# Six of the eight gate products at the end of the kernel move from VectorE to GpSimd

### What is the reference?

```python
def rms_norm(x, g):
    y = xf * lax.rsqrt(jnp.mean(xf * xf, axis=-1, keepdims=True) + EPS)
    return y * g
...
f = channel_mixer(a, w_ff1[layer], w_ff2[layer])   # square(relu(a @ w1)) @ w2
h = h + mod[5] * rms_norm(f, g[3])                 # mod[5] * g[3] is the gate row
```

### What was edited?

GpSimd gets the six in-place products of tiles 0, 1 and 2, each after the squares of its half. VectorE keeps the eight additions, the roots, the residual sums and the two products of tile 3. It waits for GpSimd before each residual of tiles 0 to 2, and its order changes: the residual of tile 2 comes ahead of the products of tile 3 and ahead of the last addition, and each product of tile 3 follows its own addition or the sum ahead of it.

```diff
+        s_pgated = sem("last_output_gated")
...
+            pool.wait_ge(s_grow, GATE_MOVED["post11"])
+            for t, half in last_halves(NTL)[:6]:
+                a = slice(512 * half, 512 * half + 512)
+                pool.wait_ge(s_sq, sq_index["post11", t, half] + 1)
+                pool.tensor_tensor(xn[:, t, a], xn[:, t, a], gate[:, 0, a],
+                                   ALU.mult).then_inc(s_pgated, 1)
...
                 post = "post11"
-                columns = lambda t, half: gate_columns_of(post, t, 512 * half, 512, half)
                 settled = lambda: dve.wait_ge(s_gated, gated[0])
+                by_pool = lambda n: dve.wait_ge(s_pgated, n)
                 add(0, 0)
                 add(1, 0)
-                columns(0, 0)
                 add(0, 1)
-                columns(1, 0)
                 add(1, 1)
-                columns(0, 1)
-                columns(1, 1)
                 post_root(post, 0, 2)
                 add(2, 0)
+                by_pool(3)
+                residual(post, 0)
+                by_pool(4)
+                residual(post, 1)
+                add(2, 1)
+                post_root(post, 2, 1)
+                add(3, 0)
+                by_pool(6)
+                residual(post, 2)
+                gate_aside(post, 3, 0, f2_last + 7)
+                add(3, 1)
+                gate_aside(post, 3, 1, f2_last + 8)
+                post_root(post, 3, 1)
                 settled()
-                residual(post, 0)
-                add(2, 1)
-                residual(post, 1)
-                columns(2, 0)
-                columns(2, 1)
-                add(3, 0)
-                post_root(post, 2, 1)
-                add(3, 1)
-                gate_aside(post, 3, 0, f2_last + 7)
-                gate_aside(post, 3, 1, f2_last + 8)
-                settled()
-                residual(post, 2)
-                post_root(post, 3, 1)
                 residual(post, 3, gated_last)
```

### Where does the old version spend its time?

One profiled execution on the slowest core, in us unless ns is written; L12 is line 12 of the kernel. 1 busy time (PEld: TensorE's weight loads), 2 busy tenths in 40 slices (PEclk: granted clock), 3 DMA queues, 4 the chain that ended last, 5 costly groups with the idle time before them and its releaser, 6 DMA issues. The chain is left out here.

```text
span 1604.1 us, 24867 instructions
## 1 busy us (share of the span) xinstructions
PE 1551.0 (97%) x9368; PEld 1347.5 (84%) x9368; DVE 1271.6 (79%) x2029; ACT 843.0 (53%) x1509; POOL 156.8 (10%) x171
## 2 busy tenths in 40 slices
PE   7999999999899999999999999999999899999997
PEld 4999888878679999998888877988878778888886
DVE  5889778776679888879989688876784778777778
ACT  5443366766366545555444575326674655444452
POOL 1000176332000000000000000003440000000000
PEclk9999999999899999999999999999999999999999
DMA  9533522002614565579964724443023132233221
GB/s 358 190 134 110 164 55 55 11 20 112 236 39 171 204 218 201 206 255 338 320 214 84 158 72 145 171 158 105 7 80 140 55 130 105 106 105 118 105 79 53
DMA packets 70486, 224.13 MB, mean 140 GB/s; under 512 B 14560, under 2 KB 33888, under 8 KB 55520
## 3 DMA queue, kind: packets, MB, share of 16 engines
q1 hardware_dynamic: 55872, 219.37, 39.6%
q10 hardware_dynamic: 14496, 3.18, 1.2%
HBM read 184.48 MB, written 27.30 MB: 132 GB/s over the span
## 5 line engine op out<-in xcount | busy, mean ns | idle before, releaser
L1439 PE MATMUL ps<-whi,ahi 128*128 128x256 f32 (+1 forms) x496 | 149.0, 300 | 1.9 <-DVE alo L4054 1.6
L1441 PE MATMUL ps<-whi,alo 128*128 128x256 f32 (+1 forms) x496 | 147.1, 297 | 0.0
L1440 PE MATMUL ps<-wlo,ahi 128*128 128x256 f32 (+1 forms) x496 | 147.1, 297 | 0.0
L1441 PE MATMUL ps<-ahi,wlo 128*128 128x512 f32 (+2 forms) x368 | 138.7, 377 | 0.0
L1804 PE MATMUL ps<-whi,tok_hi 128*128 128x512 f32 x336 | 130.9, 390 | 0.4 <-DVE tok_lo L3670 0.4
L1804 PE MATMUL ps<-whi,tok_lo 128*128 128x512 f32 x336 | 130.8, 389 | 0.0
L1804 PE MATMUL ps<-wlo,tok_hi 128*128 128x512 f32 x336 | 130.7, 389 | 0.0
L1439 PE MATMUL ps<-ahi,whi 128*128 128x512 f32 (+1 forms) x336 | 128.4, 382 | 2.3 <-DVE wlo L2940 1.9
L1440 PE MATMUL ps<-alo,whi 128*128 128x512 f32 (+1 forms) x336 | 127.7, 380 | 0.0
L2648 ACT ACTIVATE whi<-down_land 128x1024 fp32r<-128x1024 f32 x56 | 59.3, 1059 | 98.8 <-PE ps L1804 86.2
L3347 DVE SCALAR_TENSOR_TENSOR ada_junk<-mod_raw,silu_rows 128x1024 bf16<-128x1024 f32 x80 | 97.7, 1221 | 14.9 <-DMA mod_raw<-in_w_ada_t 12.0
(11 more groups left out here) (352 smaller groups left out, 4308.9 us busy)
## 6 DMA issues: line engine op xcount, KB each, us to landing
raw<-in_w_ff SPq DMA_DIRECT2D x48, 1024.0 KB, 4.8
tok_in<-token_rows SPq DMA_DIRECT2D x56, 384.0 KB, 4.0
mod_raw<-in_w_ada_t SPq DMA_DIRECT2D x16, 1024.0 KB, 6.7
down_land<-in_w_ff SPq DMA_DIRECT2D x32, 512.0 KB, 5.8
token_rows<-hs SPq DMA_DIRECT2D x40, 384.0 KB, 3.4
raw<-in_w_ada_t SPq DMA_DIRECT2D x12, 1024.0 KB, 4.9
mod_raw<-in_w_ada_t SPq DMA_DIRECT2D x24, 512.0 KB, 5.5
raw<-in_w_in_odd SPq DMA_DIRECT2D x9, 1024.0 KB, 4.9
```

What stands on the lines that cost most here:

```text
L1439: pe.matmul(dst, lhs[0], rhs[0], start=first, stop=False)
L1440: pe.matmul(dst, lhs[0], rhs[1], start=False, stop=False)
L1441: return pe.matmul(dst, lhs[1], rhs[0], start=False, stop=last)
```

### How long did it take before?

| | us |
|---|---|
| median of 3 runs (lowest, highest) | 1607.05 (1605.93, 1608.2) |
| the profiled execution | 1605.87 |
| its span in the trace | 1604.1 |
| TensorE busy | 1551.0 (97%) |
| VectorE busy | 1271.6 (79%) |
| ScalarE busy | 843.0 (53%) |
| GpSimd busy | 156.8 (10%) |

### What did the forecast say?

TensorE was to set the pace until about 1595.2 us, then VectorE's path to the last store. At best 1.5 us less there, taken as a 1.3 us gain, gave 1605.8 us, range 1604.3 to 1607.5.

### Did it help?

New time over old: 1.0014, so close to no change.

The kernel got slower: 1608.78 us (median of 20 runs, 1607.06 to 1610.29) against 1606.43 us before in the same sessions (median of 20 runs, 1604.91 to 1608.2). The ratio is 1.0014, 95% interval 1.0008 to 1.0020; the medians are 2.35 us apart. The profiled execution took 1607.97 us, its span 1606.2 us.

A forecast was written before the change was run, and what follows sets the result against it.

The forecast's parts named there:

- The path behind TensorE gets at most 1.5 us shorter: After TensorE's end: last addition, square sum, root and residual of tile 3, ending near 1599.4 to 1599.5 instead of 1601.02 us.
- A product of 512 columns takes GpSimd 1.2 to 1.3 us, and six fit by about 1593.2 us: GpSimd's moved products: length estimated from its 768-column addition of 1.82 us; six fit between 1583 and about 1593.2 us.
- VectorE's order finishes about 0.3 us late for the last addition: Ahead of the last addition: root of tile 2 waiting for squares, then addition, residual and product, about 0.3 us late.
- GpSimd at half speed beside a busy VectorE: Slower case: 2.55 us a product, sixth at about 1598.3, time 1610.2 us; chance of over 0.2% slower 0.04.
- 4 us leave VectorE, no gain by itself: Six products of 0.69 us leave VectorE ahead of TensorE's end, only making room to reorder work before the last addition.

### Why was the prediction wrong?

The prediction forecast 1605.8 us, a gain of 1.3; the kernel took 1608.78 us, 2.35 us more than before. The main cause is that operations of VectorE with two inputs in SBUF, and one other, that start while a product of GpSimd runs do not finish before that product: four of them took 3.70 us longer in all, and all of it fell ahead of the last addition. With GpSimd's products and the waits for them left out, the same four were back at their lengths, and the kernel took 1605.31 us; with the products made into a spare buffer that nobody waits for, it took 1609.7 us in the same session. That the time stayed within 0.2% of before, which the prediction gave 0.92, bears out nothing of its account: the direction was wrong, and each variant tried stayed within 0.2% as well.

- **The path behind TensorE gets at most 1.5 us shorter: right.** From the start of the last addition to the end of the last residual the trace has 4.04 us after and 5.69 before, 1.65 us less. The residual of tile 2 and the first product of tile 3 are off it.
- **A product of 512 columns takes GpSimd 1.2 to 1.3 us, and six fit by about 1593.2 us: right in the length, late in the end.** Five took 1.27 to 1.30 us, and one took 1.51, which started under a residual. The sixth ended at 1595.98, since the addition ahead of its squares came 2.98 us later, counted from the first addition, than with GpSimd's products left out (11.78 against 8.80 us). No wait of VectorE for GpSimd came of it: with the products put into a spare buffer and the waits left out, the last addition started 3.96 us behind TensorE's end, against 3.95 with them.
- **VectorE's order finishes about 0.3 us late for the last addition: the step that failed.** The prediction added up VectorE's lengths from the trace before, as if they would hold beside a busy GpSimd, and put the holding up of VectorE at nothing without a reason. With GpSimd's products left out the last addition did start 0.23 us behind TensorE's end. With the products running it started 3.95 us behind it. The difference, 3.72 us, is the stretch of four operations: 0.16 to 1.06 us and 0.17 to 1.22 us in the root of tiles 0 and 1, 1.28 to 2.31 us in the second of their two residuals, 0.22 to 0.94 us in the root of tile 2.
- **GpSimd at half speed beside a busy VectorE as the way to a slower kernel, 1610.2 us: right that the two engines meet, wrong in who pays.** Back to back, GpSimd's products took 1.28 to 1.30 us, not 2.55, and VectorE waited, up to 1.05 us for an operation of two columns. Only the product that started under a residual was itself longer, by 0.2 us.
- **4 us leave VectorE, no gain by itself: true of the end, but the account had another entry.** Counted from TensorE's end to the end of the span, the new order with VectorE's own products is 0.38 us longer than before; taking the products away from it is worth 1.90 us, and letting GpSimd run them costs 3.73 us, which leaves the 2.21 us between the two kernels' traces. More was lost than came free.

It could have been read in the trace before, near the opening, where GpSimd scales two tiles from SBUF. Rows of the kernel before, GpSimd first, then VectorE (start, us, engine, line, operation):

```profile
37.59 2.65 POOL L2889 TENSOR_SCALAR h<-h,norm_rstd 128x1024 f32<-128x1024 f32 x2 [22.12 <-DVE norm_rstd L2980]
...
34.22 0.69 DVE L4054 TENSOR_TENSOR alo<-tmp,ahi 128x512 fp32r<-128x512 f32 x1 [2.36 <-ACT ahi L2832]
...
38.05 1.20 DVE L4054 TENSOR_TENSOR alo<-tmp,ahi 128x512 fp32r<-128x512 f32 x1 [0.63 <-ACT ahi L2832]
...
42.23 0.69 DVE L4054 TENSOR_TENSOR alo<-tmp,ahi 128x512 fp32r<-128x512 f32 x1 [0.79 <-ACT ahi L2832]
```

The same subtraction takes 0.69 us with GpSimd idle and 1.20 us when it starts while GpSimd works. All seven other rows of this line and width are 0.69 us. The mean of its group hides this; the single rows show it.

### What carries over to other kernels?

Work moved from VectorE to GpSimd is not simply gone from VectorE: here a running product of about 1.3 us held an operation of 0.17 us for 1.05 us. Before such a move, look in the trace for a stretch where both engines work, and compare single rows of one VectorE operation with GpSimd busy and idle; then count which of VectorE's operations beside the moved work read two tiles from SBUF, and whether they are on the path. Here an addition out of PSUM kept its 0.69 us beside GpSimd, and the small steps of a root, which nobody would look at, carried 2.67 of the 3.70 us (0.90, 1.05 and 0.72).

### What did the runs show of the hardware?

- A VectorE operation with two inputs in SBUF that started while GpSimd ran a product out of SBUF did not finish before the product did: two columns took 1.06 us instead of 0.16, one column 0.94 instead of 0.22, a residual 2.31 instead of 1.28. The two-column step and the TENSOR_SCALAR behind it ended 0.02 and 0.03 us behind the third and the fourth of four back-to-back products, one step a product. An addition with one input in PSUM took 0.69 us either way.
- The other way round, a product that started under a residual took 1.51 us instead of 1.27 to 1.30, and the residual kept its 1.28 us.
- The Trainium skill, "SBUF — State Buffer", section "Who interferes with whom", has this rule: a VectorE instruction with two SBUF inputs contends with a GpSimd instruction that reads SBUF and not with one that only writes, and the one that comes second is blocked until the first is done. The traces agree: beside GpSimd's products such operations waited, as told above, and when GpSimd filled a buffer in the place of each product, in 1.27 us and only writing, the two residuals took their 2.47 us and the one-column step its 0.22 us.
- The TENSOR_SCALAR of two columns waited under a fill as well (1.10 us instead of 0.17) and under a product (1.22), and that of one column under neither (0.15 us).
- The same section of the Trainium skill says that a `tensor_scalar` can enter a mode that takes both of VectorE's ports, which contends with any GpSimd work; the waits of the two-column operation agree with that, and no run here shows the mode itself.
- Such a wait stands in the profile as the length of the VectorE operation, not as idle time before it: VectorE's rows of idle time in this stretch name only ScalarE and TensorE.
